# Scatter products in two groups of eight, an earlier first gate, and a shared last scaling

**Trace summary.** One profiled execution on the slowest core, in us unless ns is written; L12 is line 12 of the kernel. 1 busy time (PEld: TensorE's weight loads), 2 busy tenths in 40 slices (PEclk: granted clock), 3 DMA queues, 4 the chain that ended last, 5 costly groups with the idle time before them and its releaser, 6 DMA issues.

```text
span 998.2 us, 18216 instructions
## 1 busy us (share of the span) xinstructions
PE 964.3 (97%) x8062; PEld 745.5 (75%) x8062; DVE 448.4 (45%) x700; ACT 278.4 (28%) x450; POOL 73.8 (7%) x81
## 2 busy tenths in 40 slices
PE   5999899999998999999999999999999999999995
PEld 5999899999998999988887656566565656556552
DVE  4758957444465558674434123141323224141314
ACT  4555432223225456545530000010001000010003
POOL 5010002214010000340000000000000000000000
PEclk9999989999999999999999999999999999999998
DMA  9775534223343444679987999999999999999992
GB/s 269 206 250 169 165 109 146 87 87 91 123 127 99 146 136 127 233 247 397 369 311 292 379 396 428 427 426 429 428 429 423 427 429 425 428 425 428 426 399 113
DMA packets 85010, 285.80 MB, mean 286 GB/s; under 512 B 5900, under 2 KB 57176, under 8 KB 71616
## 3 DMA queue, kind: packets, MB, share of 16 engines
q1 hardware_dynamic: 80896, 279.98, 73.1%
q0 software_dynamic: 1824, 4.04, 1.6%
q10 hardware_dynamic: 2208, 0.57, 0.3%
HBM read 280.36 MB, written 4.22 MB: 285 GB/s over the span
## 4 chain that ended last, share of the span: by engine, by line
PE 89%; DVE 5%; DMA 2%; issue 1%; SPq 1%; ACT 1%; DVEq 0%; POOL 0%; ACTq 0%; POOLq 0%
PE bank L928 24%; PE bank L1317 23%; PE bank L1339 10%; PE bank L1289 6%; PE bank L945 3%; PE bank L947 3%; PE bank L946 3%; PE bank L881 2%; DMA arena<-in_w_in 2%; PE bank L1299 2%; PE bank L1358 1%; PE bank L1300 1%; PE bank L1044 1%; SPq L365 1%; PE bank L1216 1%
## 5 line engine op out<-in xcount | busy, mean ns | idle before, releaser
L928 PE MATMUL bank<-xTr,hi 128*128 128x256 f32 x1344 | 251.3, 288 | 3.7 <-DVE ring_r L1516 3.7
L1317 PE MATMUL bank<-arena 128*64 128x256 f32 x2048 | 232.3, 381 | 1.0 <-DVE arena L1927 1.0
L1516 DVE TENSOR_TENSOR ring_r<-arena,hi 128x1024 fp32r<-128x1024 f32 x132 | 163.7, 1250 | 131.4 <-ACT hi L609 129.4
L928 PEld LDWEIGHTS bank<-xTr,hi 128*128 128x128 f32 x1344 | 210.5, 193 | 10.7 <-DVE ring_r L1516 5.1
L1317 PEld LDWEIGHTS bank<-arena 128*64 128x64 f32 x2048 | 144.5, 137 | 82.1 <-issue 15.0
L928 PE MATMUL bank<-xTr,ring_r 128*128 128x256 f32 x672 | 190.7, 284 | 0.0
L609 ACT ACTIVATE hi<-arena 128x1024 fp32r<-128x1024 f32 x132 | 138.9, 1061 | 116.6 <-PE bank L928 81.2
L928 PEld LDWEIGHTS bank<-xTr,ring_r 128*128 128x128 f32 x672 | 129.6, 193 | 0.0
L1339 PE MATMUL bank<-arena,const 128*64 128x512 f32 x448 | 100.8, 597 | 0.0
L1923 DVE TENSOR_TENSOR arena<-arena,bank 128x512 f32<-128x512 f32 x60 | 63.9, 1111 | 40.6 <-PE bank L1300 40.6
L1339 PEld LDWEIGHTS bank<-arena,const 128*64 128x64 f32 x448 | 30.3, 137 | 54.5 <-issue 52.0
(11 more groups left out here) (309 smaller groups left out, 947.3 us busy)
## 6 DMA issues: line engine op xcount, KB each, us to landing
arena<-in_expert_w_up SPq DMA_DIRECT2D x30, 2048.0 KB, 20.6
arena<-in_expert_w_gate SPq DMA_DIRECT2D x29, 2048.0 KB, 22.5
arena<-in_w_in SPq DMA_DIRECT2D x50, 1024.0 KB, 5.3
arena<-in_expert_w_down SPq DMA_DIRECT2D x24, 2048.0 KB, 21.2
arena<-in_w_out SPq DMA_DIRECT2D x16, 1024.0 KB, 8.8
arena<-in_expert_w_down SPq DMA_DIRECT2D x14, 1024.0 KB, 13.3
arena<-in_expert_w_gate SPq DMA_DIRECT2D x6, 1024.0 KB, 6.6
arena<-in_expert_w_up SPq DMA_DIRECT2D x4, 1024.0 KB, 9.5
```

What stands on the lines that cost most here:

```text
L928: ins = MM(PJ[n % 2][:, h * U:(h + 1) * U], a, b, start=h + q + tt + k == 0, stop=h == 1 and q == 3 and tt == 3 and k == 2)
L1317: ins = MM(bank[7 if last and st_ else 2 + st_][CAP * a:CAP * a + CAP, c // 2 * U:(c // 2 + 1) * U], xg[:, t, CAP * a:CAP * a + CAP], slot ...
L1516: TT(ring_r[:, n % 2, q, :], ring[:, n % 2, q, :], hi[:, g % NHI, :].bitcast(f32), ALU.subtract).then_inc(s["lo_done"], 1)
```

**Timings so far.**

| what | value |
|---|---|
| median of 3 runs (lowest, highest) | 998.23 us (995.63, 998.45) |
| profiled execution, its time and its span | 1000.01 us, 998.2 us |
| PE, DVE, ACT, POOL busy | 97%, 45%, 28%, 7% of the span |
| share of the chain that ended last: PE, DVE | 89%, 5% |
| first gate of quad 0 begins | 537.36 us |
| scatter of quad 0's result begins (in quad 1) | 596.93 us |
| quad 7: end of the gate piece ahead of the last scatter block; first stage transposed | 948.58 us; 953.32 us |
| weights issued from 880 to 906 us, until they land | 30.5 to 31.8 us (medians) |
| gate weights of quad 7's first stage: issued; first used | 892.42 us; 930.83 us |
| POOL, a product of two 128x512 f32 tiles of another stage | 1.51 us mean (x10); others 1.28 to 2.16 us |
| ACT, square of a 128x512 f32 tile near the end | 0.63 us |
| the last four stores, until they land | 2.7 us (median) |

**Reference program.**

```python
x = x + (y @ w_out[l]).astype(x.dtype)            # mixers before this
x = x + hier_moe(rmsnorm(x, norm_ffn[l]), ...)
return rmsnorm(x, norm_final)

def hier_moe(x, ...):
    # combine[token, e]: weight of expert e for the token, zero for all but 2 of the 32
    for e in range(N_EXPERTS):                    # EXPERT_HIDDEN = 256
        h = jax.nn.silu(xt @ w_gate[e]) * (xt @ w_up[e])
        out = out + combine[:, e:e + 1] * (h @ w_down[e]).astype(jnp.float32)

def rmsnorm(x, g, eps=RMS_EPS):
    y = xf * lax.rsqrt(jnp.mean(xf * xf, axis=-1, keepdims=True) + eps)
    return (y * g.astype(jnp.float32)).astype(x.dtype)
```

**Change tried.** The blocks of the scatter are issued in two groups of eight matmuls (blocks 0 and 1, then 2 and 3), and the odd blocks go to `bank[4]` and `bank[5]`. The very first gate waits for one block of gathered tokens before its first four column tiles, and for the second before the next four; before, it waited for two blocks. At the end POOL multiplies tokens 128 to 255 by the gain into `x2z` as each 512 columns are added up, and ACT multiplies `x2z` by the inverse root in four pieces; before, DVE did both in two pieces of 1024 columns. The variance of tokens 128 to 255 is reduced between the scalings of the other half. One semaphore is renamed to make room for `z_done`.

```diff
@@ SP, the stores
-                    sp.wait_ge(s["go"], (2, 4, 5, 6)[2 * m + half])
+                    sp.wait_ge(s[("go", "sq3_done")[m]], 2 * half + (2, 10)[m])
@@ POOL, the end
             rsqrt(st[:, 0:NM])
-            for m in range(NM):
-                rsqrt(st[:, m:m + 1])
+            pool.wait_ge(s["route_done"], 1)
+            more = pool.value_load(ovi[0:1, 0:1], min_val=0, max_val=1)
+            p_ = more * (2 * NGR * (ROUNDS - 1)) + (2 * NGR - 1)
+            pool.wait_ge(gain3_ld, 16)
+            for n in range(4):
+                cols_ = slice(n * 512, (n + 1) * 512)
+                pool.wait_ge(s["sct_ev"], p_ * 8 + (n + 1))
+                step(G.tensor_tensor(x2z[:, cols_], x2n[:, 1, cols_], gain3[:, cols_], ALU.mult), s["z_done"])
+                if n == 1:
+                    rsqrt(st[:, 0:1])
+            rsqrt(st[:, 1:2])
@@ ACT, the end
+            act.wait_ge(s["rstd_done"], NRSTD)
+            for n in range(4):
+                cols_ = slice(n * 512, (n + 1) * 512)
+                act.wait_ge(s["z_done"], n + 1)
+                step(A_(x2n[:, 1, cols_], x2z[:, cols_], ACT.Copy, scale=st[:, 1:2]), s["sq3_done"])
@@ PE, gate_up
                     for t in range(8 * (c % 2), 8 * (c % 2) + 8):
+                        if first and st_ == 0 and c == 0 and t % 4 == 0:
+                            pe.wait_ge(s["ga_ev"], t // 4 + 1)
@@ PE, scatters and quad
                     for m in range(NM):
-                        if n:
-                            pe.wait_ge(s["sct_ev"], q * 8 + (2 * n + m - 9))
-                        scatter(nxt, m, bank[m], yg[:, n % 2])
-
-                pe.wait_ge(s["ga_ev"], q * 4 + 2)
+                        if n >= 2:
+                            pe.wait_ge(s["sct_ev"], q * 8 + (2 * n + m - 11))
+                        scatter(nxt, m, bank[4 * (n % 2) + m], yg[:, n % 2])
+
+                if not first:
+                    pe.wait_ge(s["ga_ev"], q * 4 + 2)
                 gate_up(0, 0)
...
                 scatters(0)
+                scatters(1)
                 gate_up(0, 1)
-                scatters(1)
                 if not first:
                     gate_up(0, 2)
                 scatters(2)
+                scatters(3)
                 gate_up(0, 3)
-                scatters(3)
                 gate_up(1, 0)
@@ DVE, adds
-                            add_scattered(n, m, bank[m], q * 8 + (2 * n + m - 7))
+                            add_scattered(n, m, bank[4 * (n % 2) + m], q * 8 + (2 * n + m - 7))
@@ DVE, the end
             for n in range(4):
+                if n == 2:
+                    variance3(1)
                 cols_ = slice(n * 512, (n + 1) * 512)
                 STT(x2n[:, 0, cols_], bank[n][:, :], st[:, 0:1], gain3[:, cols_], ALU.mult, ALU.mult).then_inc(s["go"], 1)
-            variance3(1)
-            v.wait_ge(s["rstd_done"], step.count[s["var_ready"]])
-            for half in range(2):
-                cols_ = slice(half * 1024, (half + 1) * 1024)
-                STT(x2n[:, 1, cols_], x2n[:, 1, cols_], st[:, 1:2], gain3[:, cols_], ALU.mult, ALU.mult).then_inc(s["go"], 1)
```

More of the change, by code:

```diff
@@ L150, in build @@
         yg2, sq_dump, x2n, gain3 = at_r("yg2", 160, 2, 2, 512), at(144, 512), at(112, NM, DM), at(176, DM)
+        x2z = at(128, DM)
         e32 = at(178.75, NM, NGR, NEX)
@@ L238, in build @@
             gnw_done sc_ps sm_done ex_done pn_done pt_ps pt_ev o_ps osq_done yc_done oT_ps dconv0 dconv1
-            wo_ev sq_done x2p_done x2o_done tx_ps txa_ev txb_ev lgm_ps rw_scaled gate_half logit_dif exp_done goh_done h_half
+            wo_ev sq_done x2p_done x2o_done tx_ps txa_ev txb_ev lgm_ps rw_scaled gate_half logit_dif exp_done z_done h_half
             rank_ps total_ps keys_done cw_done coef_half route_done low_used high_used sel_done ga_ps ga_ev coef_ps coef_ev th_done h_done
@@ L446, in build @@
         NPAR = 18
+        NRSTD = 2 * NM + NCH + 3
         @block.gpsimd
@@ L1260, in _ @@
             keep_clock(14)
-            pe.wait_ge(s["goh_done"], 1)
+            pe.wait_ge(s["logit_dif"], 3)
             R = bank[1]
@@ L1877, in _ @@
                     goh[:, :, :].unsqueeze(3).to_broadcast([P, NM, NGR, NPAIR]),
-                    in_pair[:, :, :].unsqueeze(2).to_broadcast([P, NM, NGR, NPAIR]), ALU.mult), s["goh_done"])
+                    in_pair[:, :, :].unsqueeze(2).to_broadcast([P, NM, NGR, NPAIR]), ALU.mult), s["logit_dif"])
             v.wait_ge(s["exp_done"], 2)
@@ L2003, in _ @@
             for n in range(4):
+                if n == 2:
+                    variance3(1)
                 cols_ = slice(n * 512, (n + 1) * 512)
                 STT(x2n[:, 0, cols_], bank[n][:, :], st[:, 0:1], gain3[:, cols_], ALU.mult, ALU.mult).then_inc(s["go"], 1)
-            variance3(1)
-            v.wait_ge(s["rstd_done"], step.count[s["var_ready"]])
-            for half in range(2):
-                cols_ = slice(half * 1024, (half + 1) * 1024)
-                STT(x2n[:, 1, cols_], x2n[:, 1, cols_], st[:, 1:2], gain3[:, cols_], ALU.mult, ALU.mult).then_inc(s["go"], 1)
+            assert step.count[s["var_ready"]] == NRSTD
 INPUTS = ["x", "w_in", "w_out", "norm_mix", "norm_ffn", "norm_final", "rwkv_mu", "rwkv_w0", "rwkv_w2", "rwkv_a0",
```

**Predicted.** PE was taken to set the time, busy for the whole 56.30 us of quad 6. Gains of 4.9 + 0.7 + 0.4 = 6.0 us gave about 992.3 us; the prediction was 992.5 us, range 990.3 to 995.5.

**After the run.** About level: a run takes 0.40% less time than it did.

| | before | after |
|---|---|---|
| median of 20 runs each | 998.60 us | 994.68 us |
| lowest, highest | 995.63, 1000.71 us | 991.12, 996.61 us |
| ratio, 95% interval | | 0.9960 (0.9951 to 0.9968) |
| profiled execution: time; span | 1000.01; 998.2 us | 994.09; 992.3 us |

The account below looks back on a forecast made before the run.

Parts of the forecast that it names:

- Change of matmul kind: Between gate and scatter products on PE: 0.35 us per return trip, four trips become two in seven quads, 4.9 us gained.
- The first gate: At the first gather: the gate starts while DVE still scales the second gathered block, gaining 0.7 us.
- The weight stream: Quad 7's gate weights land some 5 us ahead of use; PE comes 4 us sooner, and that margin just holds.
- The end: Last scaling: four ACT pieces replace DVE's two scalings of 2.48 us and start earlier as POOL allows; 0.4 us gained.
- The earlier start: Last scaling: after POOL's last two products the second root is there near 992, against 992.5 us.
- The four ACT pieces: Last scaling: priced by the 0.63 us of ACT's squares, about 2.6 us, in place of DVE's 2.48 us.
- The risk that DVE comes late: Before the first stage's transposition: DVE holds it some 1.5 us in each of seven quads, 10.5 us, about 1003 us.

**Why the prediction was right in direction and too large.**

The measured time, 994.68 us, is faster than before by 3.9 us (ratio 0.9960, interval 0.9951 to 0.9968), and inside the forecast range of 990.3 to 995.5. The forecast gain was 6.0 us by its sum, which leaves 992.2 us of the 998.23 given; the forecast was 992.5. The main cause of the gain is the regrouping of the scatter products, which makes PE change between kinds of matmul half as often: with the regrouping alone the kernel took 994.29 us against 998.62, and the six middle quads (quad 1's scatter to quad 7's) took 333.44 us instead of 337.52. The main cause of the shortfall is a pause of 1.30 us of PE at the end of the last quad, between the last down products and the first matmul of the final scatter.

- **Change of matmul kind, forecast at 0.35 us for each round trip between gate and scatter products: right.** The forecast was 14 x 0.35 = 4.9 us in seven quads. Measured: 4.08 us in the six middle quads, 0.34 us a trip. In quad 7 itself the saving is there too where nothing hides it: with a part of the weights left out of the stream, quad 7 up to the final scatter took 47.31 us against 47.99 before, 0.68 us for two trips.
- **The first gate, forecast to start 0.7 us earlier: nearly right.** The stage from the first gather to quad 1's scatter fell from 64.10 to 63.25 us, 0.85 us, and with the regrouping undone and the rest kept it was 63.26 us. DVE's 0.70 us was priced, while PE stood idle for 0.78 us there, with the handovers to DVE and back; the last 0.07 us has no named cause.
- **The weight stream, said to be some 5 us ahead of its use in quad 7 and to hold when PE comes 4 us sooner: this step failed.** It compared the landing of quad 7's gate weights with the time when PE needs them, and it looked at the first stage's weights alone. There it was right: their margin fell from 5.0 us (landed at 925.8, used at 930.8) to 2.2 us. The margin of the second stage's gate weights fell from 4.3 us (landed at 945.4, used at 949.7) to 0.9 us (landed at 941.6, used at 942.6). It held in the profiled execution after, but not in two others: PE waited 0.24 us for these weights with the regrouping alone and 0.39 us with PE's branch taken away.

  And the step did not look behind it, at the last down weights. Counted from the first gather, the down products of quad 7 end 5.6 us sooner than before, and their last weights land only 2.2 us sooner, with the stream at 427 GB/s in both kernels. They used to land 6.7 us ahead of the end of the down products and now land 3.2 us ahead. PE's sequencer, the part that sends instructions to the matrix unit and runs ahead of it, needs that lead: right behind the last down products it takes a branch over a long block that doesn't run here, and this branch takes 3.4 to 4.3 us, with a fetch of 16 KB of instructions in it. It used to begin 4.4 us ahead of the end of the down products. Now it begins 3.2 us ahead, 0.06 us after the weights have landed, takes 4.29 us, and the final scatter starts 0.17 us behind it: 4.29 + 0.17 - 3.16 = 1.30 us of pause. The 0.68 us that quad 7 saved became a loss of 0.68 us. Two runs show from both sides that both parts are needed: without the branch, with the weights just as late (2.5 us ahead), the pause is 0; with the branch and 1.5 MiB less in the stream (weights 5.4 us ahead) it is 0 as well.
- **The end, forecast at 0.4 us of gain from sharing the last scaling among POOL and ACT: both terms were mis-sized, and nothing or a little less is left.** The earlier start was forecast as about 0.5 us, and in the profile it is 0.50 us (the last scaling starts 9.73 us after the first final scatter, not 10.23). That agreement is luck, for part of it comes from the pause, in which the last operands of the scatter get ready: in the three kernels with the new end and no pause the scaling starts 9.95 to 9.96 us after the scatter, 0.27 us earlier than before. The four ACT pieces were priced at the 0.63 us that one square takes, about 2.6 us; they take 0.72 us each and follow each other every 0.75 us, 2.98 us together, against the 2.48 us of DVE's two pieces. From first final scatter to end the changed kernel took 15.76 us against 15.83. Without the pause the new end took 15.93 to 16.00 us in three runs, the old one 15.83; with the pause the new end took 15.76, the old one 15.67. So the new end costs 0.1 to 0.2 us in the profiles.
- **The risk that DVE comes late and holds the transposition, 1.5 us in each of seven quads: it stayed a risk.** PE shows no wait from quad 1's scatter to the pause; with 55.6 us a quad it is busy all the time.

The sum with the measured terms: -4.08 - 0.85 + 0.68 - 0.07 = -4.3 us in the profiled pair, -3.9 us by the medians. The rest of the difference between the two profiles, 1.58 us, lies ahead of everything that changed.

Three things stay open. The runs don't show what sets the sequencer's lead of 4.4 us where no weights hold it, nor why the branch takes 3.41 us in one kernel and 4.29 us in another. And the regrouping came with other banks for the odd blocks; the banks weren't tried alone, though each change of kind costs the same with them as without.

**What to carry to other kernels.**

Grouping small products of another kind pays by the time of the first product of a kind minus that of an ordinary one, on both sides of the group, times the number of groups saved; here 0.34 us each, and it came out to a few hundredths. When an engine is made faster beside a stream that is already saturated, list every load in the last stage with its landing and its use, not only the first: the slack shrinks with the gain accumulated. A wait is not the only price of a late load; a sequencer that is held at one loses its lead, and the next branch becomes visible. In the trace, look for the branch itself and compare its start with the last landing. A row of equal instructions is to be priced by the time from one start to the next, not by how long one of them takes: the squares of 0.63 us started every 0.75 to 0.83 us in the kernel before, and by that pace four pieces make 3.0 us or more, close to the 2.98 us measured.

**What the runs showed of the hardware.**

- PE's branch over a long block took 3.4 to 4.3 us in five kernels, with a 16 KB fetch in the instruction queue 1.0 to 1.8 us after its start. It is hidden when the matrix unit still has that much queued work: it began 4.4 us ahead of the end of the down products in three kernels without a pause, and 3.2 and 2.4 us ahead in two with pauses of 1.30 and 1.22 us.
- A multiplication by a column with ACT's Copy on a 128x512 f32 tile took 0.72 us, one every 0.75 us in a row of four. The Square with a sum took 0.63 us, with a read of the sum of 0.19 us that overlaps its end, one every 0.75 to 0.83 us.
- POOL's product of two 128x512 f32 tiles took 1.27 to 1.30 us at the end of the kernel, beside DVE at work. In another stage the same operation took 1.28 us in the median of ten; the mean of 1.51 us there comes from a few slow ones, up to 2.33 us.
